# An encoder layer on eight cores: when the memory keys and values are made, which tile stores the converted weights, and three smaller reorderings

### What is the reference?

```python
for l in range(DEPTH):                                   # DEPTH = 1, x is (4, 4096, 1024)
    h = rmsnorm(x, ffn1_pre[l])
    x = x + 0.5 * rmsnorm(swiglu(h, ffn1_w_gate[l], ffn1_w_up[l], ffn1_w_down[l]), ffn1_post[l])
    h = rmsnorm(x, mix_pre[l])
    z = h @ w_in[l]
    q, k, v, gu, gv, qm = jnp.split(z, splits, axis=-1)
    q = apply_axial_rope(rmsnorm(q.reshape(b, s, N_Q_HEADS, HEAD_DIM), q_norm[l]), cos, sin)
    k = apply_axial_rope(rmsnorm(k.reshape(b, s, N_KV_HEADS, HEAD_DIM), k_norm[l]), cos, sin)
    br_attn = gqa_blocks(q, k, v) @ w_proj_attn[l]
    br_gmlp = gmlp_spatial_gate(jax.nn.gelu(gu), jax.nn.gelu(gv), ...) @ w_proj_gmlp[l]
    kvm = rmsnorm(mem, mem_norm[l]) @ w_mem_kv[l]        # mem is (4, 256, 1024)
    km, vm = jnp.split(kvm.reshape(b, MEM_LEN, 2, MEM_HEADS, MEM_HEAD_DIM), 2, axis=2)
    br_mem = memory_cross_attention(qm, km[:, :, 0], vm[:, :, 0]) @ w_proj_mem[l]
    gates = jax.nn.sigmoid(h @ w_branch_gate[l] + b_branch_gate[l]).reshape(b, s, N_BRANCH, D_MODEL)
    x = x + rmsnorm(merged @ w_out[l], mix_post[l])      # merged: the three branches by their gates
    h = rmsnorm(x, ffn2_pre[l])
    x = x + 0.5 * rmsnorm(swiglu(h, ffn2_w_gate[l], ffn2_w_up[l], ffn2_w_down[l]), ffn2_post[l])
```

### Which lines change?

The memory keys and values move from the first tile to the fifth (`MEM_TILE`), with their tokens' load, norm and transposes. Pair jj is stored in tile 1 + jj // 3, so every tile up to that one casts it. The halving of `gpost` moves behind the first tile's gate-and-up steps. In the seam the eighth tile's keys are squared, roped and scaled ahead of the fourth query block, with columns of their own in the head sums. `w_out`'s second slab is loaded as two halves of one unit each, and the products wait for each half where they reach it.

```diff
@@ in_gate (PSUM plan)
+    if t != MEM_TILE or j <= 10:
+        return {2: kv_fills(t - 1)[:1], 5: kv_fills(t - 1)[1:2], 10: kv_fills(t - 1)[2:]}.get(j, []) if t else []
...
-    return {3: tr, 9: mk[:2], 10: mk[2:], 11: mv}.get(j, [])
+    return {12: tr, 14: mk[:2], 15: mk[2:], 17: mv}.get(j, [])
@@ unit_plan, and GpSimd's loads alike
-            if t == 0 and jj == 5:
+            if t == MEM_TILE and jj == 7:
                 load(("mkv", 0), 2, ("mk", 3))
                 load(("mkv", 1), 2, ("mv", 1))
             pair(t, jj)
...
-        load(("wo", tb, 1), 2, ("wo", tb, 3))
+        load(("wo", tb, 1), 1, ("wo", tb, 3))
+        load(("wo", tb, 2), 1, ("wo", tb, 3))
@@ stored_in
-    return key[2] // 3 if key[0] in ("wg", "wu") and key[1] < NA else 0
+    return 1 + key[2] // 3 if key[0] in ("wg", "wu") and key[1] < NA else 0
@@ sp
-            for b in range(2):
-                e.dma_start(out=tbuf[b][:, :], in_=mem[b * 128:(b + 1) * 128, :]
-                            ).then_inc(s[f"mem{b}"], T.up(f"mem{b}", by=16))
...
-            for jj in range(3):
-                first_half(0, jj)
             for t in range(NA):
                 for jj in range(3, NJ // 2):
+                    if t == MEM_TILE and jj == 3:
+                        for b in range(2):
+                            e.wait_ge(s["xres"], T.at("xres", "dn", t - 1, 2 + b))
+                            e.dma_start(out=tbuf[b][:, :], in_=mem[b * 128:(b + 1) * 128, :]
+                                        ).then_inc(s[f"mem{b}"], T.up(f"mem{b}", by=16))
                     first_half(t, jj)
@@ pool
                 if t == 0:
                     for c in range(8, 11):
                         load_wd(0, c)
+                    for jj in range(3):
+                        load_pair(1, jj)
@@ act
                 if tb == 0:
-                    e.wait_ge(s["qs"], T.at("qs", tb, 3))
                     keys_sq(NA - 1)
+                    head_sqrt(("k", NA - 1), 8, 32)
@@ dve
-            e.wait_ge(s["gp0"], T.at("gp0", 0))
-            e.tensor_scalar(out=gpost[0][:, :], in0=gpost[0][:, :], scalar1=0.5, scalar2=None, op0=ALU.mult
-                            ).then_inc(s["gph"], T.up("gph", 0))
-            e.wait_ge(s["gph"], T.at("gph", 0))
             for t in range(NA):
                 g_next = 0 if t + 1 < NA else 8
                 glu(t, in_glu(t))
+                if t == 0:
+                    e.wait_ge(s["gp0"], T.at("gp0", 0))
+                    e.tensor_scalar(out=gpost[0][:, :], in0=gpost[0][:, :], scalar1=0.5, scalar2=None, op0=ALU.mult
+                                    ).then_inc(s["gph"], T.up("gph", 0))
+                    e.wait_ge(s["gph"], T.at("gph", 0))
...
-                query(tb, 3)
                 if tb == 0:
-                    e.wait_ge(s["qs"], T.at("qs", tb, 3))
+                    e.wait_ge(s["qs"], T.at("qs", tb, 2))
                     values(NA - 1)
                     keys_sum(NA - 1)
                     keys_rope(NA - 1)
                     keys_scale(NA - 1)
+                query(tb, 3)
+                if tb == 0:
                     keys(NA - 1)
@@ pe, in_gate_up and the output projection
-                    if j == 9:
+                    if j == 14:
                         e.wait_ge(s["hT"], T.at("hT", "mem", 1))
                         loaded("mkv", 0)
-                    if j in (9, 10):
-                        for m in range(2 * j - 18, 2 * j - 16):
+                    if j in (14, 15):
+                        for m in range(2 * j - 28, 2 * j - 26):
                             mem_keys(m)
-                    if j == 11:
+                    if j == 17:
                         loaded("mkv", 1)
                         for b in range(2):
                             mem_values(b)
...
                             for k in range(8):
+                                if i6 == 0 and a == 1 and k % 4 == 0:
+                                    loaded("wo", tb, 1 + k // 4)
```

More of the change, by code:

```diff
@@ L25 @@
 NT = NA + NB
+MEM_TILE = 4
 SC_A = 0.125
@@ L68, in in_gate @@
 def in_gate(t, j):
-    if t:
-        return {2: kv_fills(t - 1)[:1], 5: kv_fills(t - 1)[1:2], 10: kv_fills(t - 1)[2:]}.get(j, [])
+    if t != MEM_TILE or j <= 10:
+        return {2: kv_fills(t - 1)[:1], 5: kv_fills(t - 1)[1:2], 10: kv_fills(t - 1)[2:]}.get(j, []) if t else []
     mk = [("mk", (m,), ("kmt", m), m % 2) for m in range(4)]
@@ L231, in take @@
         n += k
-    for b in range(2):
-        take(("n", "mem", b))
     for b in range(4):
@@ L246, in stat_plan @@
             take(("n", t + 1), 3)
+        if t == MEM_TILE:
+            for b in range(2):
+                take(("n", "mem", b))
         for b in range(4):
@@ L320, in build_pass @@
         gqk = sb("gqk", [128, 2, 128], F32)
-        hs = [sb(f"hs{i}", [128, 32], F32) for i in range(3)]
+        hs = [sb(f"hs{i}", [128, 40], F32) for i in range(3)]
         gpost0 = sb("gpost0", [128, D], F32)
@@ L402, in build_pass @@
             tok_names += [("x2", tb)] + ([NA + tb + 1] if tb + 1 < NB else [])
-        tok2_names = ["mem"] + [("x1", t) for t in range(NA)]
+        tok2_names = [("x1", t) for t in range(MEM_TILE)] + ["mem"] + [("x1", t) for t in range(MEM_TILE, NA)]
         def tok_slot(name, b):
@@ L478, in load_mix @@
                 if tb == 0:
-                    converted(name, i)
+                    converted(name, min(i, 1) if name == "wo" else i)
                 load((name, tb) if name in ("q", "gv", "qm", "gm") else (name, tb, i), src)
@@ L510, in first_half @@
                 for name, dst in (("wg", wg16a), ("wu", wu16a)):
-                    at_store = (name, jj // 3, jj)
-                    if t == jj // 3:
+                    at_store = (name, 1 + jj // 3, jj)
+                    if t == 1 + jj // 3:
                         store_w(at_store, dst[jj])
-                    elif t > jj // 3:
+                    elif t > 1 + jj // 3:
                         sem = f"ws{place[at_store][0]}"
@@ L575, in sp @@
                 two_branches(tb, 4)
-                for i in range(2):
-                    load_mix(tb, "wo", i, out16[i])
+                load_mix(tb, "wo", 0, out16[0])
+                load_mix(tb, "wo", 1, out16[1][:, 0:2048])
+                load_mix(tb, "wo", 2, out16[1][:, 2048:4096])
                 for jj in range(NJ // 2):
@@ L710, in silu, with head_sqrt @@
                     behind(j)
-            def head_sqrt(key, n):
+            def head_sqrt(key, n, at=0):
                 e.wait_ge(s["hsum"], T.at("hsum", *key))
-                e.activation(out=hs[1][:, 0:n], in_=hs[0][:, 0:n], func=AF.Sqrt, bias=EPS, scale=1.0 / 64.0
+                e.activation(out=hs[1][:, at:at + n], in_=hs[0][:, at:at + n], func=AF.Sqrt, bias=EPS, scale=1.0 / 64.0
                              ).then_inc(s["hrt"], T.up("hrt", *key))
@@ L748, in behind @@
                     if t and j == 7:
-                        head_sqrt(("k", t - 1), 8)
+                        head_sqrt(("k", t - 1), 8, 32)
                     if j == 7:
                         sqrt_ahead(t + 1)
+                    if t == MEM_TILE and j in (8, 9):
+                        e.wait_ge(s[f"mem{j - 8}"], T.at(f"mem{j - 8}"))
+                        square(tbuf[j - 8][:, :], ("n", "mem", j - 8))
                 return behind
@@ L765, in act @@
                 norm_x(0, b)
-            for b in range(2):
-                e.wait_ge(s[f"mem{b}"], T.at(f"mem{b}"))
-                square(tbuf[b][:, :], ("n", "mem", b))
             for t in range(NA):
@@ L810, in act @@
                                  ).then_inc(s["qmt"], T.up("qmt", tb, m))
-                if tb == 0:
-                    head_sqrt(("k", NA - 1), 8)
                 for c in range(4):
@@ L914, in head_sums, with head_rstd @@
                                        axis=AX.X, op=ALU.add)
-            def head_rstd(key, n):
+            def head_rstd(key, n, at=0):
                 e.wait_ge(s["hrt"], T.at("hrt", *key))
-                e.reciprocal(out=hs[2][:, 0:n], in_=hs[1][:, 0:n]).then_inc(s["hrs"], T.up("hrs", *key))
+                e.reciprocal(out=hs[2][:, at:at + n], in_=hs[1][:, at:at + n]).then_inc(s["hrs"], T.up("hrs", *key))
             def rope_table(c, which):
@@ L943, in keys_sum @@
             def keys_sum(t):
-                head_sums(("k", t), mxf[2], 8, 0).then_inc(s["hsum"], T.up("hsum", "k", t))
+                head_sums(("k", t), mxf[2], 8, 32).then_inc(s["hsum"], T.up("hsum", "k", t))
             def keys_rope(t):
@@ L951, in keys_scale @@
             def keys_scale(t):
-                head_rstd(("k", t), 8)
+                head_rstd(("k", t), 8, 32)
                 e.wait_ge(s["hrs"], T.at("hrs", "k", t))
@@ L955, in keys_scale @@
                                 in0=mxf[0].rearrange("p (h d) -> p h d", d=64),
-                                in1=hs[2][:, 0:8].unsqueeze(2).to_broadcast([128, 8, 64]), op=ALU.mult
```

(40 more changed lines are left out.)

### Where does the old version spend its time?

The page is one execution under the profiler, slowest core; times in us unless marked ns, Lnnn a source line. Parts: engine busy times, 40 slices in busy tenths (PEclk is TensorE's granted clock), DMA queues, the critical chain, the costliest instruction groups (busy, mean ns, idle before and its releaser), DMA issues.

```text
span 2784.7 us, 33782 instructions; the slowest of 8 cores (2754.0 to 2784.7 us)
## 1 busy us (share of the span) xinstructions
PE 2495.9 (90%) x11776; PEld 1104.0 (40%) x11776; DVE 986.7 (35%) x1312; ACT 1101.2 (40%) x1553; POOL 81.0 (3%) x143
## 2 busy tenths in 40 slices
PE   5689989999999999588879989979999879899888
PEld 2234444444444444232334433334433334333344
DVE  3123232433434243522442443342523432533422
ACT  2113131323223242278532279322399222497211
POOL 1100000000000000001000000000000000000000
PEclk8878999999999999899999999989999989999999
DMA  9857858474445543279433310224300324200331
GB/s 204 143 137 158 149 149 179 149 174 147 114 164 124 151 131 108 95 106 124 111 121 121 128 47 8 95 91 151 110 20 10 119 102 131 87 8 31 114 129 53
DMA packets 79651, 312.87 MB, mean 112 GB/s; under 512 B 9152, under 2 KB 15552, under 8 KB 72256
## 3 DMA queue, kind: packets, MB, share of 16 engines
q1 hardware_dynamic: 65776, 238.22, 25.0%
q0 software_dynamic: 13712, 72.49, 18.0%
HBM read 350.65 MB, written 55.57 MB: 146 GB/s over the span
## 4 chain that ended last, share of the span: by engine, by line
PE 71%; DMA 11%; DVE 7%; ACT 6%; issue 3%; SPq 0%; DVEq 0%; POOL 0%; ACTq 0%; POOLq 0%
PE pa L1240 30%; PE pb L1252 13%; PE pa L1391 4%; ACT mx L833 4%; PE pb L1439 3%; PE pa L1393 3%; PE pb L1409 3%; PE pb L1411 3%; PE pa L1439 2%; DMA sg<-tbuf 2%; DMA wun<-wu 2%; DMA x1s<-xr 2%; PE pb L1442 2%; DMA wd<-wd 1%; DMA gpost<-rows 1%
## 5 line engine op out<-in xcount | busy, mean ns | idle before, releaser
L1240 PE MATMUL pa<-hT,wun 128*128 128x512 bf16 x4096 | 919.5, 387 | 53.1 <-DMA wun<-wu 31.2
L1240 PEld LDWEIGHTS pa<-hT,wun 128*128 128x128 bf16 x4096 | 404.8, 99 | 554.3 <-issue 127.0
L833 ACT ACTIVATE mx<-pa 128x1024 bf16<-128x1024 f32 x528 | 507.0, 1021 | 32.2 <-PE pa L1393 30.5
L1252 PE MATMUL pb<-wd,AT 128*128 128x512 bf16 x2112 | 480.3, 389 | 3.5 <-DMA wd<-wd 3.5
L708 ACT ACTIVATE sg<-pa 128x512 f32<-128x512 f32 x264 | 157.2, 597 | 684.7 <-PE pa L1240 684.4
L897 DVE TENSOR_TENSOR AT<-sg,pa 128x512 bf16<-128x512 f32 x264 | 181.0, 687 | 686.0 <-ACT sg L708 685.4
L1252 PEld LDWEIGHTS pb<-wd,AT 128*128 128x128 bf16 x2112 | 209.4, 100 | 257.7 <-issue 39.6
L1391 PE MATMUL pa<-AT,KT 128*128 128x512 bf16 x512 | 196.9, 385 | 9.7 <-ACT mx L833 9.4
L679 ACT ACTIVATE junk<-pb 128x1024 bf16<-128x1024 f32 x64 | 65.4, 1022 | 351.3 <-PE pb L1252 288.7
L1409 PE MATMUL pb<-mx,VA 128*128 128x512 bf16 x512 | 195.8, 382 | 7.5 <-DVE tbuf L1132 5.9
L1393 PE MATMUL pa<-AT,KT 128*128 128x512 bf16 x512 | 197.2, 385 | 0.0
(11 more groups left out here) (153 smaller groups left out, 1912.5 us busy)
## 6 DMA issues: line engine op xcount, KB each, us to landing
wun<-wg1h SPq DMA_DIRECT2D x62, 512.0 KB, 4.7
wun<-wu1h SPq DMA_DIRECT2D x62, 512.0 KB, 4.7
wun<-bgh SPq DMA_DIRECT2D x24, 1024.0 KB, 5.1
wun<-wg2h SPq DMA_DIRECT2D x44, 512.0 KB, 4.7
wun<-wu2h SPq DMA_DIRECT2D x44, 512.0 KB, 5.5
xr<-xin SPq DMA_DIRECT2D x32, 512.0 KB, 4.8
wun<-wg POOLq DMA_DIRECT2D x26, 512.0 KB, 10.7
wun<-wu POOLq DMA_DIRECT2D x26, 512.0 KB, 13.0
```

The source lines that it names most:

```text
L833: e.activation(out=mx[:, i % 3, :], in_=flat(bank("qk", tb, i)), func=AF.Exp, scale=SC_A if kind == "h" else SC_M).then_inc(s["exp"], T.up ...
L1240: i = e.matmul(p[:, a, :], lhsT=weights(key, 8)[:, k, c * 128:(c + 1) * 128], rhs=hT[:, k, :], start=(k == 0), stop=(k == 7))
L1252: i = e.matmul(p[:, a, :], lhsT=AT[:, j, b * 128:(b + 1) * 128], rhs=wd[:, j, a * 512:(a + 1) * 512], start=(j == 0), stop=(j == NJ - 1))
```

### How fast was the old version?

| | us |
|---|---|
| median of 3 runs | 2780.25 (2774.62 to 2923.9) |
| the profiled execution, its own time | 2786.23 |
| its span, slowest core (2) | 2784.7; all cores 2754.0 to 2784.7 |
| TensorE matmul busy | 2495.9 (90%) |
| VectorE, ScalarE busy | 986.7 (35%), 1101.2 (40%) |
| chain that ended last | TensorE 71%, DMA 11%, VectorE 7%, ScalarE 6% |

### Faster or slower?

The edit saved 0.55% of the run time.

| | before | after |
|---|---|---|
| median of 20 runs, us | 2784.59 | 2774.87 |
| lowest run, us | 2772.09 | 2753.30 |
| ratio of the undisturbed runs | 1 | 0.9945, 95% interval 0.9926 to 0.9964 |
| at like clocks (every core's mean granted clock 0.951 or more): median, us | 2782.0 (9 runs beside the experiments) | 2757.4 (7 of the 20) |
| profiled execution: its time; span of the slowest core, us | 2786.23; 2784.7 | 2772.32; 2770.7 |

The ratio is 15.3 us of 2784.59, the row at like clocks about 25; the gain is between the two. In some executions a few cores run at a lower granted clock for a while, as cores 4 and 5 did in the second tile of the profiled one after (0.81; 97.4 us for the gate-and-up, where the other six cores took 80.2 to 82.0) and cores 2 and 3 early in the one before, and the ratio leaves out only the runs that this lengthened most.

A forecast was written before the change was run, and what follows sets the result against it. TensorE was taken as the longest engine nearly everywhere, with transfers bounding the first tile until its down-projection. Terms -37 + 29 + 4 - 10 - 4 = -18 us gave 2762 us, range 2735 to 2785.

The forecast's parts named there:

- Fewer bytes start the down-projection 37 us earlier: First tile, before its down-projection: fewer transferred bytes save 40 us, kept near 37 us by TensorE's own work there.
- The split: First tile's 40 us of transfers: memory weight casts 13 us; memory tokens, six weight stores and their six reloads 27 us.
- The 12.6 us: First tile before the change: the pair behind the memory values was issued only after them and cost 12.6 us.
- The wait for the halved gain lies inside that stretch and is not counted again: First tile, before the down-projection: TensorE's 13.6 us wait for the scaled gain adds no separate saving.
- The fifth tile pays 29 us: 9 of products and three waits of 20: Fifth tile: memory products cost about 9 us; waits on two plain loads at 5.3 us and one cast pair at about 9.
- the unlikely bad case: Tiles two to four become cast-bound and fifth-tile waits lower the clock: 30 us more, about 2792 us, still within 2%.
- The next tiles lose 4 us to more casts: Tiles after the first: eleven more pairs cast; tile two's casts beside DRAM conversions, put at 4 us lost.
- Two halves of `w_out` save 10 us: Output projections: splitting the second weight slab lets half load early, saving 2.5 of 5.3 us, four times, 10 us.
- Keys ahead of the last query save 4 us: Seam: working the keys ahead of the last query shortens the 19.6 us wait by about 4 us.

### Why was the prediction right, and where its terms were off?

The main cause: two large amounts almost cancel. The first stretch of the kernel is set by bytes, and the change takes bytes out of it, so the first down-projection starts 37 us earlier (163.2 to 126.0 us, mean of the cores). But in the fifth tile the memory weights hold four of the six weight units, the pairs behind them are issued only as those units come free, and that tile's gate-and-up stage grows by 36 us, from 80.4 to 116.5. What is left is 1.0 us from these two, and 19.4 from the seam and the four output projections, less 3.4 that the other tiles lose: 17.0 us by the stages of the profiled executions. The ratio of the runs shows 15 us, 0.55%, and the runs in which every core's mean granted clock was 0.951 or more show 25.

- *Fewer bytes start the down-projection 37 us earlier.* Measured 37.2. The split was off: I gave the memory move 17 us of transfer time and the stores with their reloads 23. With the memory work put back into the first tile the start came 24.3 us later, with the stores put back 14.4. The likely reasons, which no run separates: the memory move was priced without the wait behind its held units, which was in the trace before (11.2 us before the pair behind the first memory keys), and the stores were priced at every byte they move. The 12.6 us that I read as the cost of the pair behind the memory values was its transfer alone; TensorE waited 1.1 us for it.
- *The wait for the halved gain lies inside that stretch and is not counted again.* Right. With the halving put back a wait of 6.3 us returned (1.2 to 6.9 by core), and the down-projection still started at 125.0 us, against 126.0.
- *The fifth tile pays 29 us: 9 of products and three waits of 20.* The waits were right (5.06, 5.04 and 9.60, 19.7 in all), and so were the products (8.1). This is the step that failed in size: the clock was left out. Behind each wait TensorE ran a while at a lower clock (0.56 granted in the 6.4 us behind the first): 16 products took 6.38 us instead of 3.61, 32 took 9.19 instead of 7.07, 64 took 16.92 instead of 13.98. With nothing loaded for the memory weights the stage took 89.7 us, at a granted clock of 1.00, so the held units cost 26.8 us in the mean of the cores: 20.5 of waits and 6.3 more, which is what the clock cost. I had named a lower clock behind the waits only as part of the unlikely bad case.
- *The next tiles lose 4 us to more casts.* Measured 4.6, or 3.3 without the four cores (two on each side) whose clock was low there, and in other places. Without those cores the first down-projection took 4.0 us more (its last token block came 8 us late on the slowest core), the second tile 6.0 less, the third 0.2 less and the fourth 5.6 more. I had put it on the third tile, where casts meet conversions. With the stores put back into the first tile the places that lost recovered: the first down-projection took 44.5 us instead of 52.6, the fourth tile's gate-and-up 80.4 instead of 86.4; the second tile's took 88.2 instead of 81.2.
- *Two halves of `w_out` save 10 us.* Right in size: the wait of 5.3 us became 2.7, four times (10.7 us in the mean of the cores), and it is now for the last gated merge on VectorE, no longer for a load. The four stretches from the scores on are 11.2 us shorter together.
- *Keys ahead of the last query save 4 us.* Measured 8.2. The query's place on VectorE gave what was counted: from the rope table to the second half of the memory queries' products it took 3.8 us less. Overlooked was the wait behind it for the scaled keys (2.5 us), which is gone, since ScalarE now takes their root earlier and VectorE no longer idles 5.8 us for it; from that half to the keys' transposes the stretch is 3.0 us shorter. The other 1.4 us have no cause shown.

No run puts either of the last two back alone. The five kernels of the experiments all carry both, and in each of their profiles the stretch from the seam's first queries to the first scores took 69.2 to 69.7 us (77.4 before) and the wait ahead of the output projection 2.7.

The waits that carry the last two points: first before (TensorE for the scaled keys, VectorE for the root), then after the change.

```profile
PE pb L1295 <- DVE mx L954: 2.5, 1, 2.5
1190.28 0.20 DVE L918 RECIPROCAL hs<-hs 128x8 f32<-128x8 f32 x1 [5.83 <-ACT hs L715]
```

```profile
PE pb L1467 <- DVE AT L1168: 10.8, 4, 2.7
PE pb L1367 <- DVE mx L939: 18.3, 1, 18.3
1187.88 0.20 DVE L922 RECIPROCAL hs<-hs 128x8 f32<-128x8 f32 x1 [0.17 <-DVE mx L943]
```

So the direction, the size and the mechanism held: 18 us were forecast and 15 to 25 measured. The terms missed on both sides (+7 in the fifth tile, -4 in the seam, -1 in the output projections), and their errors offset; that the sum came as near as this is partly luck. That the fifth tile's cost is late issue and not slow transfer was argued from the chain (4.3 us from issue to landing), and then shown: the same bytes into DRAM, with no unit held, took the stage from 116.3 to 96.8 us (medians of the cores), and with no bytes to 89.7. With the memory work left in the first tile and everything else of the change kept the kernel took 2749.44 us, 0.9882 of the kernel before: that part of the change costs more (36 us in the fifth tile) than it brings (24 at the start).

### What carries over to other kernels?

A part that is moved out of a stretch set by bytes takes its transfer time away from there, but where it lands it also takes buffers: price the slots that it holds, load by load, as the time from the release of a slot to the landing of what waits for it. Add the clock: each of the three gaps of 5 to 10 us here was paid a second time in the products behind it, by 2 to 3 us. And a wait inside a stretch that transfers set was worth nothing here, since the transfers ended the stretch either way.

### What did the runs show of the hardware?

A wait of 5 us was enough to lower TensorE's clock. In the 6.4 us behind the first of the fifth tile's three waits (5.06 us) the granted clock was 0.56, near the lower of its two levels (1.2 of 2.4 GHz), after 0.94 in the 9.6 us before, which hold the wait (columns: stretch, its length, busy us and count of TensorE, weight loads, VectorE, ScalarE, GpSimd, clock, DMA share, GB/s):

```profile
659.80:669.40 9.60, 4.54 (x34) 2.41 (x33) 4.97 (x6) 1.20 (x2) 0.00 (x0) 0.94 0.62 174
669.40:675.80 6.40, 6.40 (x18) 2.38 (x19) 0.00 (x0) 0.00 (x0) 0.00 (x0) 0.56 0.00 0
```

Two casts from DRAM to DRAM, 1 MB written by each, made a plain load of 512 KB issued beside them land after 24.6 us, where such loads took 4.3 in the changed kernel; with the casts left out TensorE waited for no transfer in that tile.

The two norms of the memory tokens put a square root between the gates' functions, and ScalarE loads a table each way. ScalarE's timeline in the fifth tile after the change:

```profile
648.78 0.20 ACT L688 ACTIVATE sd<-st 128x1 f32<-128x1 f32 x1
649.01 1.28 ACT L714 ACT_TABLE_LOAD   x1
650.30 0.60 ACT L714 ACTIVATE sg<-pa 128x512 f32<-128x512 f32 x1
```

The load takes 1.28 us, and in this tile TensorE waited 1.2 us in all for VectorE behind the two norms. The Trainium skill, page "ScalarE: Activation LUTs", section "What ACT_TABLE_LOAD costs", gives about 1283 ns for the load, which agrees, and about 1380 ns of draining with every switch, which this trace does not show: the load starts 0.03 us behind the root and the next function 0.01 us behind the load.
